# Splitting the second token half of a decoder's last projection into two token parts

**Profiler page.** The page is one execution under the profiler, slowest core; times in us unless marked ns, Lnnn a source line. Parts: engine busy times, 40 slices in busy tenths (PEclk is TensorE's granted clock), DMA queues, the critical chain, the costliest instruction groups (busy, mean ns, idle before and its releaser), DMA issues.

```text
span 1255.7 us, 21650 instructions
## 1 busy us (share of the span) xinstructions
PE 1240.7 (99%) x9484; PEld 1167.7 (93%) x9484; DVE 752.1 (60%) x1198; ACT 510.2 (41%) x783; POOL 92.3 (7%) x104
## 2 busy tenths in 40 slices
PE   9999999999999999999999999999999999999996
PEld 8999998999999999999999999999999999999996
DVE  4878875577766666643356454477766666652235
ACT  5443235525545445432215434336544544542111
POOL 2000000016000000000005000005100000000001
PEclk9999999999999999999999999999999999999999
DMA  8332325312233223322312323312323322322421
GB/s 256 118 103 68 103 83 165 103 66 73 96 101 102 73 96 101 101 66 86 133 61 67 116 86 101 119 51 68 106 96 102 101 75 94 101 93 93 129 66 68
DMA packets 123821, 122.05 MB, mean 97 GB/s; under 512 B 4023, under 2 KB 121920, under 8 KB 123712
## 3 DMA queue, kind: packets, MB, share of 16 engines
q1 hardware_dynamic: 123168, 120.22, 29.6%
q0 software_dynamic: 144, 0.39, 0.1%
q10 hardware_dynamic: 416, 0.07, 0.0%
HBM read 114.51 MB, written 6.55 MB: 96 GB/s over the span
## 4 chain that ended last, share of the span: by engine, by line
PE 88%; DVE 2%; ACT 2%; DMA 1%; issue 0%
PE ps L427 23%; PE ps L423 14%; PE ps L425 14%; PE ps L424 14%; PE ps L428 11%; PE ps L450 4%; PE ps L454 2%; DMA w_raw<-in_w_sc_in 1%; ACT w_hi L405 0%; DVE tmp L2121 0%; DVE w_lo L412 0%; PE ps L915 0%; DVE tmp L2118 0%; ACT x L1434 0%; ACT x_parts L1432 0%; PE ps L886 0%
## 5 line engine op out<-in xcount | busy, mean ns | idle before, releaser
L423 PE MATMUL ps<-x_parts,w_hi 128*128 128x264 f32 (+1 forms) x1232 | 352.9, 286 | 0.0
L425 PE MATMUL ps<-x_parts,w_lo 128*128 128x264 f32 (+1 forms) x1232 | 349.2, 283 | 0.0
L424 PE MATMUL ps<-x_parts,w_hi 128*128 128x264 f32 (+1 forms) x1232 | 347.9, 282 | 0.0
L412 DVE TENSOR_TENSOR w_lo<-w_raw,w_hi 128x2048 fp32r<-128x2048 f32 (+1 forms) x98 | 223.7, 2283 | 115.5 <-ACT w_hi L405 115.0
L427 PE MATMUL ps<-x_parts,w_hi 128*128 128x512 f32 x800 | 284.0, 394 | 0.2
L405 ACT ACTIVATE w_hi<-w_raw 128x2048 fp32r<-128x2048 f32 (+1 forms) x98 | 184.1, 1879 | 154.8 <-DMA w_raw<-in_w_ffn_out 129.2
L423 PEld LDWEIGHTS ps<-x_parts,w_hi 128*128 128x128 f32 x1232 | 232.1, 188 | 10.3 <-issue 4.0
L424 PEld LDWEIGHTS ps<-x_parts,w_hi 128*128 128x128 f32 x1232 | 232.1, 188 | 0.1
L425 PEld LDWEIGHTS ps<-x_parts,w_lo 128*128 128x128 f32 x1232 | 231.9, 188 | 0.0
L428 PE MATMUL ps<-x_parts,w_lo 128*128 128x256 f32 x800 | 223.4, 279 | 0.0
L427 PEld LDWEIGHTS ps<-x_parts,w_hi 128*128 128x128 f32 x800 | 150.2, 188 | 30.8 <-DVE w_lo L412 0.6
(11 more groups left out here) (300 smaller groups left out, 1675.7 us busy)
## 6 DMA issues: line engine op xcount, KB each, us to landing
w_raw<-in_w_ffn_in SPq DMA_DIRECT2D x44, 1024.0 KB, 4.9
w_raw<-in_w_ffn_out SPq DMA_DIRECT2D x15, 1024.0 KB, 5.2
w_raw<-in_w_mix_in SPq DMA_DIRECT2D x13, 1024.0 KB, 5.2
w_raw<-in_w_sc_in SPq DMA_DIRECT2D x12, 1024.0 KB, 4.9
w_raw<-in_w_ffn_out SPq DMA_DIRECT2D x8, 768.0 KB, 4.3
w_raw<-in_w_mix_out SPq DMA_DIRECT2D x3, 1024.0 KB, 6.7
w_raw<-in_w_sc_out SPq DMA_DIRECT2D x3, 1024.0 KB, 4.9
x_tok<-in_x_prompt SPq DMA_DIRECT2D x4, 512.0 KB, 6.3
```

The lines of the kernel that those rows point to most:

```text
L412: e.tensor_tensor(lo_of(u, k, c), raw_of(u, k, c), hi_of(u, k, c).bitcast(F32), ALU.subtract).then_inc(lo_made, 1)
L423: e.matmul(out, wh, parts[:, 1, k, lo:hi], start=start, stop=False)
L424: e.matmul(out, wh, parts[:, 0, k, lo:hi], start=False, stop=False)
L425: mm = e.matmul(out, wl, parts[:, 1, k, lo:hi], start=False, stop=stop)
```

**Timings so far.**

| what | value |
|---|---|
| time, median of 3 runs | 1256.61 us (1256.18 to 1256.76) |
| the profiled execution: its own time | 1257.47 us |
| the profiled execution: span of its trace | 1255.7 us |
| TensorE matmul (PE) | 1240.7 us busy, 99% of the span, 9484 instructions |
| TensorE weight load (PEld) | 1167.7 us busy, 93% of the span |
| VectorE (DVE) | 752.1 us busy, 60% |
| ScalarE (ACT) | 510.2 us busy, 41% |
| granted TensorE clock, mean | 0.998 |
| share of PE in the chain that ended last | 88% |

**Task.**

```python
def conv_ffn(x, s_ffn, w_in, w_dw, b_dw, w_out):
    u = x @ w_in
    c, s_ffn = causal_dwconv(u, s_ffn, w_dw, b_dw)
    a, g = jnp.split(c, 2, axis=-1)
    return (jax.nn.silu(g) * a) @ w_out, s_ffn      # w_out: 2816 x 1024
...
        h, sf = conv_ffn(x, st_ffn[layer], w_ffn_in[layer], w_ffn_dw[layer], b_ffn_dw[layer], w_ffn_out[layer])
        new_ffn.append(sf)
        x = layer_norm(ALPHA * x + h, ln2_g[layer], ln2_b[layer])
```

**Patch.** The second token half of the last two feature tiles is done in two parts, 128 columns (token tile 2) and 136 columns (token tile 3 and the samples). Each part goes over all 22 blocks of K for both feature tiles, so 132 matmuls become 264, each about half as wide. The residual addition, the turns, the statistics and the normalisation of token tile 2 follow the first part; those of token tile 3 follow the second. The normalisation of tile 3 is done by VectorE in two passes where ScalarE and VectorE shared it in three, and the sample rows are stored last.

```diff
+        LAST_PARTS = [(HA, 3 * P), (3 * P, N)]
+
+        def part_acc(part, f):
+
+            o = (2 - 2 * part + f) * 512
+            return ps_t[:, o:o + LAST_PARTS[part][1] - LAST_PARTS[part][0]]
...
-            lo, hi = HALVES[half]
+            lo, hi = cols or HALVES[half]
...
-            for j in (0, 1, 2, NC, 3):
+            for j in range(NC + 1):
...
-                for h in range(2):
+                for h in range(2 if n < 3 else 1):
...
+            def last_parts(u):
+
+                for part, (lo, hi) in enumerate(LAST_PARTS):
+                    for g, (k0, k) in enumerate(K_GROUPS):
+                        for f in range(2):
+                            if g == 0:
+                                e.wait_ge(out_free, 16 * 3 + (11 + f if part == 0 else 14))
+                            at, piece = {(0, 0, 1): (0, turn_y_0), (1, 0, 1): (0, turn_y_1)}.get((part, g, f), (None, None))
+                            mm = mm_half(e, part_acc(part, f), u + 9 + g, f, 1, range(k0, k0 + k), h_parts, g == 0, g == 2,
+                                         at, piece, cols=(lo, hi))
+                            if g == 2:
+                                mm.then_inc(out_done, 1)
...
-            turn_y(1, (KD - 2, KD - 1))
+            last_parts(U_OUT[1])
+            e.wait_ge(out_free, 16 * 4 + 2)
+            turn_y(3, (KD - 2, KD - 1))
...
-                link(e.scalar_tensor_tensor(y_tok[:, 2, :], y_source(2, 0, D), y_mean[:, 2, 0:1], gain_rows[:, :], ALU.subtract, ALU.mult))
-                y_inverse(2, (2, 3))
+                weighted(3)
...
-                e.wait_ge(sem("y_normed"), 3)
-                link(e.tensor_tensor(y_tok[:, 3, :], y_tok[:, 3, :], gain_rows[:, :], ALU.mult))
-                e.tensor_tensor(y_tok[:, 3, :], y_tok[:, 3, :], bias_rows[:, :], ALU.add).then_inc(sem("y_out"), 1)
```

More of the change, by code:

```diff
@@ L412, in stage_lo, with mm_half @@
                 e.tensor_tensor(lo_of(u, k, c), raw_of(u, k, c), hi_of(u, k, c).bitcast(F32), ALU.subtract).then_inc(lo_made, 1)
-        def mm_half(e, out, u, f, half, ks, parts, first=True, last=True, at=None, piece=None, both=None):
-            lo, hi = HALVES[half]
+        def mm_half(e, out, u, f, half, ks, parts, first=True, last=True, at=None, piece=None, both=None, cols=None):
+            lo, hi = cols or HALVES[half]
             for i, k in enumerate(ks):
@@ L969, in ln_spread, with turn_y @@
                 mm.then_inc(sem("ln_spread"), 1)
-            def turn_y(h, tiles):
+            def turn_y(j, tiles):
                 for t in tiles:
[L974 to L977, removed]
+                    tr = e.transpose(bank(4 + 2 * (j % 2) + t // 4, P, (t % 4) * P, P), x32[:, t, j * P:(j + 1) * P], ident[:, :])
+                tr.then_inc(sem("y_turned"), 1)
             def finish_samples():
@@ L989, in turn_y_0 @@
                 e.wait_ge(sem("rows_out"), 3)
+                e.wait_ge(out_free, 16 * 3 + Q_LAST[3] + 1)
                 turn_y(0, range(KD))
+                turn_y(1, range(KD))
             def turn_y_1():
-                e.wait_ge(out_free, 16 * 3 + Q_LAST[3] + 1)
+                e.wait_ge(out_free, 16 * 4)
                 e.wait_ge(sem("y_normed"), 2)
-                turn_y(1, range(KD - 2))
+                turn_y(2, range(KD))
+                turn_y(3, range(KD - 2))
             def out_wait(n, q):
@@ L1064, in project_long @@
                                              (1, 1): (0, lambda: ln_spread(n, 0))}.get((g, f), (None, None))
-                            elif h:
-                                at, piece = {(0, 1): (0, turn_y_0), (2, 0): (0, turn_y_1)}.get((g, f), (None, None))
                             mm = mm_half(e, out_acc(q, h), uu, f, h, range(k0, k0 + k), h_parts, g == 0, g == 2, at, piece, out_both(q, h))
@@ L1475, in final @@
                 y_norm(1)
-                e.wait_ge(out_free, 16 * 4)
+                y_root((2,))
+                e.wait_ge(out_free, 16 * 4 + 2)
                 e.activation(fin_x[:, :, :], x32[:, :, T:N].rearrange("p t s -> p s t"), ACT.Copy).then_inc(sem("ys_copied"), 1)
-                y_root((2, 3))
-                e.wait_ge(sem("y_inverse"), 2)
-                y_norm(3)
+                y_root((3,))
                 e.wait_ge(sem("ys_var"), 1)
@@ L1936, in residual, with last_residual @@
                         ins.then_inc(sem("ln_summed"), 1)
+            def last_residual(part):
+                lo, hi = LAST_PARTS[part]
+                for f in range(2):
+                    t = KD - 2 + f
+                    e.wait_ge(out_done, 16 * 3 + 15 + 2 * part + f)
+                    e.scalar_tensor_tensor(x32[:, t, lo:hi], x32[:, t, lo:hi], ALPHA, part_acc(part, f), ALU.mult, ALU.add
+                                           ).then_inc(out_free, 1)
             def center(n, h, tiles):
@@ L2061, in final @@
                 e.tensor_scalar(fin_mask[0:NR, :, :], bc(fin_sum[0:NR, :, 0], 2, KD), 1.0 / KD, None, ALU.mult)
-                e.wait_ge(sem("y_turned"), KD)
+                e.wait_ge(sem("y_turned"), 2)
                 link(y_parts((0, 1), range(4)))
@@ L2065, in final @@
                 y_inverse(1, (0, 1))
+                last_residual(0)
                 e.wait_ge(sem("ln_rows_loaded"), 32)
@@ L2069, in final, with weighted, biased @@
                     e.tensor_tensor(y_tok[:, j, :], y_tok[:, j, :], gain_rows[:, :], ALU.mult).then_inc(sem("y_gained"), 1)
[L2070 to L2075, removed]
+                def weighted(j):
+                    e.wait_ge(sem("y_mean_made"), j + 1)
+                    link(e.scalar_tensor_tensor(y_tok[:, j, :], y_source(j, 0, D), y_mean[:, j, 0:1], gain_rows[:, :], ALU.subtract, ALU.mult))
+                    y_inverse(j, (j,))
+                def biased(j):
+                    e.wait_ge(sem("y_inverse"), j)
+                    e.scalar_tensor_tensor(y_tok[:, j, :], y_tok[:, j, :], y_inv[:, j, 0:1], bias_rows[:, :], ALU.mult, ALU.add
+                                           ).then_inc(sem("y_out"), 1)
+                e.wait_ge(sem("y_turned"), 3)
+                link(y_parts((2,), range(4)))
+                y_means((2,))
+                weighted(2)
+                biased(2)
+                e.wait_ge(sem("y_turned"), 4)
+                y_parts((3,), range(3))
+                last_residual(1)
+                e.wait_ge(sem("y_turned"), 5)
+                link(y_parts((3,), (3,)))
+                y_means((3,))
                 e.wait_ge(sem("ys_turned"), 1)
@@ L2078, in final @@
                 e.bn_aggr(fin_mean[0:NR, :], fin_parts[0:NR, :]).then_inc(sem("ys_mean"), 1)
-                e.wait_ge(sem("y_mean_made"), 4)
-                link(e.scalar_tensor_tensor(y_tok[:, 2, :], y_source(2, 0, D), y_mean[:, 2, 0:1], gain_rows[:, :], ALU.subtract, ALU.mult))
-                y_inverse(2, (2, 3))
+                weighted(3)
                 e.wait_ge(sem("ys_mean"), 1)
                 e.wait_ge(sem("ys_all"), 1)
-                e.tensor_copy(fin_all[0:NR, :], bank(1, NR, 0, 1))
+                link(e.tensor_copy(fin_all[0:NR, :], bank(1, NR, 0, 1)))
                 link(e.tensor_tensor(fin_off[0:NR, :], fin_mean[0:NR, 0:1], bank(1, NR, 0, 1), ALU.subtract))
@@ L2087, in final @@
                                        fin_mean[0:NR, 1:2].broadcast_to([NR, 2]), ALU.mult, ALU.add).then_inc(sem("ys_sq"), 1)
-                e.wait_ge(sem("y_inverse"), 2)
-                e.scalar_tensor_tensor(y_tok[:, 2, :], y_tok[:, 2, :], y_inv[:, 2, 0:1], bias_rows[:, :], ALU.mult, ALU.add
-                                       ).then_inc(sem("y_out"), 1)
                 e.wait_ge(sem("fin_loaded"), 2 * NS * 16)
-                link(e.scalar_tensor_tensor(fin_y[0:NR, :], bank(0, NR, 0, P), fin_all[0:NR, 0:1], fin_gain[0:NR, :], ALU.subtract, ALU.mult))
+                e.scalar_tensor_tensor(fin_y[0:NR, :], bank(0, NR, 0, P), fin_all[0:NR, 0:1], fin_gain[0:NR, :], ALU.subtract, ALU.mult)
+                biased(3)
                 e.wait_ge(sem("ys_root"), 1)
```

**Predicted.** TensorE was taken to bound the changed stretch, with VectorE's normalisations and a store ending the kernel. The sum was 1256.6 + 13.3 - 3.1 = 1266.8 us, given as 1266.5 us, range 1260 to 1270.

**Effect.** New time over old: 1.0083, so slower.

The changed kernel takes 1267.06 us (median of 4 runs, 1266.71 to 1267.44) against 1256.68 us before. The ratio is 1.0083, with a 95% interval of 1.0067 to 1.0099: it is slower by 10.4 us, and the interval holds 8.4 to 12.4 us. The profiled execution took 1267.44 us, and its span is 1265.6 us.

What follows compares the result with a forecast made beforehand.

Steps and rivals of the forecast that it cites:

- the pace taken from plain fp32: Last matmul stretch: 0.1115 us for each of the 264 matmuls, from plain fp32 matmuls of 128 columns; 29.4 us.
- The cost of the stream: Last matmul stretch: 264 matmuls take 29.4 us against 16.1 us before, 13.3 us more, all on the path.
- The gain of the tail: After the last matmul: two last tile 3 passes, half the last statistics, some residual addition go; about 3.1 us.
- The way to the other side: Last stretch: loads do not bind, stream stays about 16.1 us, only the tail counts, 1253.5 us; faster by over 0.2%: 0.11.
- The other alternative: Last stretch: narrow fp32r at twice the 128-column record of plain fp32, about 1296 us; chance one in eight.

**Why the prediction was right.**

The prediction had 1266.5 us in a range of 1260 to 1270, and 1267.06 us was measured.

**The main cause.** The kernel became 10.4 us slower because its last matmul stretch, from the first to the last start of the 132 or 264 matmuls, grew by 13.49 us, while the tail behind it shrank by only 3.22 us. Each matmul needs a new 128 x 128 fp32r weight block, and at full clock the next one was not ready in less than 0.111 us, whether 64, 128 or 136 columns were streamed meanwhile. The 264 matmuls of 128 and 136 columns run at 0.1115 and 0.1117 us each, only 9% less than the 0.122 us of the 132 matmuls of 264 columns that they replace. The stretch, on the path from end to end (with the transposes that turn tokens into rows), went from 19.06 to 32.55 us. With the split alone put into the old kernel, order and tail untouched, the kernel took 1269.75 us, 12.8 us more than before, and the stretch grew by 13.27 us. With half of the weight columns in each load and all streamed columns kept, the changed kernel took 1254.66 us, and its matmuls 0.062 to 0.064 us. With half of the streamed columns and all weights kept, a matmul still took 0.1117 us at full clock.

**How the rows told it beforehand.** The old trace held no fp32r matmul as narrow as 128 columns. It did hold plain fp32 ones, at 0.1115 us, which left open whether their columns or their loads set the pace. One more row of that trace shows that the columns alone would have given that pace:

```profile
120.47 1.89 PE L787 MATMUL ps<-v_tok,k_tok 128*128 128x256 f32 x8
```

Less the last record of 0.378 us, these eight plain fp32 matmuls of 256 columns follow each other every 0.216 us, about twice 0.1115 us for twice the columns. So it is partly luck that the pace taken from plain fp32 was right to the digit; it says nothing of fp32r by itself. What spoke for the loads was the length of a load: 192 ns for 128 weight columns and 109 ns for 32, so about 0.86 ns a column and 110 ns for 128. By that alone the sum would have been 264 x 0.110 - 16.1 = 12.9 us, and the time within 0.4 us of the one predicted. The run with 64 weight columns found 0.83 ns a column. The Trainium skill, "TensorE: Matmul & The Clock Gate", section "LDWEIGHTS (loading the stationary operand)", gives the load time as about the number of weight columns divided by 1.2 GHz, from which 107 ns for 128 columns is an estimate. This case agrees, with 0.83 ns a column and 111.5 ns a matmul. The Trainium skill, "TensorE: Matmul & The Clock Gate", section "Back-to-back issue gap", gives about 81 ns a matmul for a sustained stream with 128 streamed columns. Here it was 111.5 ns, and the measurement decides.

**The cost of the stream** was predicted as 264 x 0.1115 - 16.1 = 13.3 us. The traces show 13.23 us for the matmuls alone, and 13.49 us with two transposes more that now stand in the stretch, which the prediction did not count.

**The gain of the tail** was predicted as 3.1 us: the two last passes over token tile 3 (1.21 and 1.22 us), half of the last statistics, and a little of the residual addition. The traces show 12.32 us before and 9.10 us after, so 3.22 us. The medians of the changed kernel and of the split alone differ by 2.7 us. That the sum is so close is in part luck. Tile 3 was ready 3.44 us sooner, but the sample rows then ended the chain 0.45 us behind it, which the prediction did not count, and the rest of the trace after VectorE's last pass was 0.23 us shorter. The mechanism did what it was meant to do; the stream cost four times what it gave back.

**The way to the other side** was that loads do not bind, with 1253.5 us. The run with half the weight columns is nearly that case, and its 1254.66 us suggests that the change would have won about 2 us (1.0 to 3.4 by its interval) if narrow matmuls ran at the pace of their columns. The other alternative, narrow fp32r at twice the record of plain fp32 (1296 us), is not what happened: they ran at that record's pace.

**What to carry to other kernels.**

Before splitting a matmul stream to start a tail earlier, price the stream by its weight loads. Here a load of 128 columns hid under 264 streamed columns (0.122 us a matmul) and not under 136 or 128, so each matmul that the split added cost about a whole load; with 64 columns it would have cost no less at full clock (0.1117 us). The price is paid for all of the stream (13.3 us here) and the gain only once at the end (3.2 us). When a trace has no matmul of the new shape, the lengths of loads with fewer weight columns give an estimate of what a load costs, to be set beside the pace of the wider matmuls.

**What the runs showed of the hardware that was not expected.**

The granted clock fell though TensorE had no gap. With 64 columns streamed under each 128-column weight block, at 0.1117 us a matmul, the granted clock was 1.00 until 1230.5 us and 0.50 (1.2 of 2.4 GHz) from about 1231 us to the kernel's end. The stream had begun at 1223.81 us and held, besides, 16 transposes and three matmuls of 128 columns; the run took 1288.71 us, 21.7 us more than with 128 and 136 columns at the same pace. With 128 and 136 columns the clock over the whole stretch was 1.00, and with 64 weight columns and all streamed columns the mean clock of the execution was 0.998. With 64 columns the matmul records cover all of the time at full clock (1224.00 to 1230.50 us) and at half of it (1231.50 to 1275.00 us), so busy time shows neither how much the array streams nor at which clock. Leaving out work made the kernel slower; what in that stream lowered the clock no run here separates.
